# Hybrid encoder trunk on eight cores: the FFN in two passes of 1024 tokens

## The chip, the cores and the metric

The kernel runs on the 8 cores of one Trainium2 chip. Each core computes 3 of the 24 sequences by itself, and the time is that of the slowest core, in device microseconds (us). Engines are named as in the profile: PE (TensorE matmul, PEld its weight loads), DVE (VectorE), ACT (ScalarE), POOL (GpSimd) and SP (SyncE, which here only issues DMAs).

## What is computed

Every sequence (2048 tokens of 1024 features) goes through one layer: RMSNorm, an input projection, retention heads beside an S5 state space, an output projection and a residual add. Then comes the part that the change touches, the gated FFN with a centred convolution of width 3 between the up-projection and the activation, and the final RMSNorm:

```python
z = h @ w_up                                   # (2048, 1024) @ (1024, 2 * 2816)
zp = jnp.pad(z, ((0, 0), (1, 1), (0, 0)))
z = zp[:, :-2] * conv_w[0] + zp[:, 1:-1] * conv_w[1] + zp[:, 2:] * conv_w[2] + conv_b
val, gate = jnp.split(z, 2, axis=-1)
x = x + (jax.nn.gelu(gate) * val) @ w_down     # (2048, 2816) @ (2816, 1024)
return _rms_norm(x, norm_final)
```

## The kernel before

The program is five instruction streams, one for each engine, written out by hand in order, with a wait on a semaphore wherever one needs another. The FFN is `sp_ffn`, `pool_ffn`, `act_ffn`, `dve_ffn` and `pe_ffn`. z is kept transposed: the 128 partitions are channels and the free axis is tokens. The 2816 value channels and the 2816 gate channels are 22 tiles each (`NCT`).

**Units.** Tokens are cut into 5 windows of 410 (`WIN`, the last has 408), held in `GROUPS` of 2, 2 and 1. A unit is one channel tile c in one window w, so a sequence has 110 of them; a group runs over c and, inside, over its windows. The units of a sequence use two sets of buffers in turn (`k % 2`): two PSUM banks for z (value and gate) in banks 0 to 3, two SBUF tiles `acc` and one `glb`. For the convolution each window reads one column more on either side, so a matmul has 409 to 412 columns. In one unit

- PE computes the value half (8 matmuls, L1558) and then the gate half (8 more). For each half it first waits for `v_c2`, DVE's last reading of that bank two units back.
- ACT evicts each half from PSUM with the middle tap as scale and the bias (L855) and then runs Gelu (L836) of the unit before this one. The first eviction waits for `g_aT` of two units back, when `acc` is free.
- DVE adds the left tap of value and of gate (L1239) and then the right tap of value and of gate (L1244).
- POOL multiplies Gelu(gate) by value into `aT` (L640, and L642 where the window runs over the end of the ring of 1024 tokens).

**Down-projection.** When two units of the next group have been issued, PE runs `down` for the tiles of 128 tokens that are complete (6, 6 and 4 of them), 44 matmuls of 512 columns each (L1543), in PSUM banks 4 to 7. DVE adds the residual (L1222), ACT squares (L843), POOL makes the reciprocal root (`rstd`, L567 and L569) and DVE scales into `yo` (L1227); SP stores `yo`.

**Loads.** The up-weights come in 11 pairs of channel tiles (`wup`, 1 MB each), once for each group, into `NWU` = 3 buffers. Pair n may be loaded when PE is done with pair n - 3 (`load_wup`). SP issues in one order: pair 0 during the output projection; at the start of the FFN pairs 1 and 2, then all of `wdn` (5.6 MB), three tiles of `x1` and `nfbc`, and pair 3 behind them. In `sp_norm_ahead` it loads x tiles of the next sequence, with `nmixb` behind the first, and then waits for the last `g_aT` before `wv`.

Of the kernel before, what the change touches and what calls it, by code (L numbers as in the profile page):

```python
# [100 lines left out]
def emit(nc, counts):  # L101
# [38 lines left out]
    with contextlib.ExitStack() as st:  # L140
        big = st.enter_context(nc.sbuf_tensor("big", [128, CAP // 2], BF16))
        ph = [st.enter_context(nc.psum_tensor("ph%d" % i, [128, 1024], F32)) for i in range(4)]
# [100 lines left out]
        xt = [at(132.5 + 4 * i, 4096, F32) for i in range(NX)]  # L243
        hbs = [at(152.5 + 2 * i, 2048) for i in range(2)]
        nmixb = at(156.5, 4096, F32)
        junk = at(160.5, 2048)
        wv = at(162.5, 8192, BF16, "p (k n) -> p k n", k=8)
        wu = at(170.5, 8192, BF16, "p (k n) -> p k n", k=8)
        WSm = [at(130 + 16 * i, 16384, BF16, "p (g r k m) -> p g r k m", g=16, r=2, k=2) for i in range(2)]
# [36 lines left out]
        wup = [at(kb, 8192, BF16, "p (k v n) -> p k v n", k=8, v=2) for kb in (152.5, 132.5, 140.5)]
        nfbc = at(148.5, 4096, F32)
        M.top = MBASE + 160 * 1024 + 512
        acc = [[M.alloc(WIN * 4, F32) for vg in range(2)] for sl in range(2)]
        glb = [M.alloc(WIN * 4, F32) for _ in range(2)]  # L290
        M.top = MBASE + 170 * 1024 + 512
        yo = [M.alloc(4096, F32) for _ in range(2)]
        junk3 = M.alloc(2048)
# [36 lines left out]
        a_ss3, g_rs3, v_yo, st_y = sig("a_ss3"), sig("g_rs3"), sig("v_yo"), [sig("st_y%d" % i, 16) for i in range(2)]  # L330
# [15 lines left out]


# [4 lines left out]
        def sp_program(sync):  # L352
# [28 lines left out]
            sync.wait_ge(*st_y[0][NSEQ - 1, 14])  # L381
            sync.wait_ge(*st_y[1][NSEQ - 1, 15])


        def sp_norm_ahead(sync, s):
            if s > 0:
                sync.wait_ge(*p_z[s - 1, GROUPS[-1][-1], NCT - 1, 1])
            for i in range(NX):
                sync.dma_start(out=xt[i], in_=x_d[s, i * 128:(i + 1) * 128, :]).then_inc(*l_xt[i](s, i))
                if i == 0:  # L390
                    sync.dma_start(out=nmixb, in_=nmix_d.partition_broadcast(128)).then_inc(*l_nm(s))
            if s > 0:
                sync.wait_ge(*g_aT[s - 1, GROUPS[-1][-1], NCT - 1])
            else:
# [58 lines left out]
        def sp_outproj(sync, s):  # L453
            for i in range(17):
# [4 lines left out]
                if i == 2:  # L459
# [3 lines left out]
                    load_wup(sync, s, 0, 0)  # L463
# [5 lines left out]
        def load_wup(sync, s, gi, cp):  # L469
            n = gi * NPAIR + cp  # L470
            if n >= NWU:
                pg, pc = divmod(n - NWU, NPAIR)
                sync.wait_ge(*p_z[s, GROUPS[pg][-1], pc * 2 + 1, 1])
            elif s == 0 and n == 0:
                sync.wait_ge(*cv_up[NPAIR - 1, 1])
            sync.dma_start(out=wup[n % NWU].rearrange("p k v n -> p (k v n)"), in_=wU[:, cp * 4096:(cp + 1) * 4096]).then_inc(*l_wup[n % NWU](s, n))

        def sp_ffn(sync, s):
# [12 lines left out]
            def store_y(gi):  # L491
                for i in TILES[gi]:
                    sync.wait_ge(*v_yo[s, i])
                    sync.dma_start(out=y_d[s, i * 128:(i + 1) * 128, :], in_=yo[i % 2]).then_inc(*st_y[i % 2](s, i))
                    if i + 3 < 16:
                        load_x1(i + 3)

            for gi in range(len(GROUPS)):
                for cp in range(1 if gi == 0 else 0, NWU):
                    load_wup(sync, s, gi, cp)  # L500
                if gi == 0:
                    if s == 0:
# [1160 lines left out]
```

## Time and profile before

| | us |
|---|---|
| time before, median of 2 (3148.36 to 3154.37) | 3151.37 |
| profiled execution | 3152.64 |
| span of its slowest core (core 5) | 3151.0 |
| spans of the 8 cores | 3130.2 to 3151.0 |
| PE busy | 2645.4 (84%) |
| DVE busy | 1942.1 (62%) |
| ACT busy | 1280.5 (41%) |
| POOL busy | 924.9 (29%) |
| mean granted TensorE clock, core 5 | 0.939 |

The span is that from the first to the last instruction of a core. PE's busy time is made of matmuls whose ends are modelled, so it can hide short waits; where a pace matters it is read from the distance between starts. All times on the trace are from the start of the span. The FFN of the three sequences begins at 723, 1688 and 2648 us.

### The profile page before, as it was taken

How to read it: one execution, taken by the hardware profiler on the slowest of the kernel's cores; microseconds unless marked ns; L12 is line 12 of the kernel's file. 1: busy time of each engine (PE TensorE's matmuls, PEld its weight loads, DVE VectorE, ACT ScalarE, POOL GpSimd, SP SyncE). 2: the span in 40 equal slices, each digit the busy share in tenths (PEclk: the TensorE clock that was granted, in tenths of full speed). 3: DMA queues.
4: the chain of work that ended last, by engine and by line, in shares of the span. 5: the costliest groups of instructions: out<-in, count | busy, mean ns of one | idle time of the engine just before them, and what ended most of it. 6: DMA issues, size and time to landing. Idle time of an engine off the chain costs nothing.

```text
span 3151.0 us, 46072 instructions; the slowest of 8 cores (3130.2 to 3151.0 us)
## 1 busy us (share of the span) xinstructions
PE 2645.4 (84%) x14664; PEld 1356.1 (43%) x14664; DVE 1942.1 (62%) x2896; ACT 1280.5 (41%) x2099; POOL 924.9 (29%) x1041
## 2 busy tenths in 40 slices
PE   0279887679999998978589999998988679999998
PEld 0245443334444444533254444444534344444444
DVE  7944977246737564688446737654597536746744
ACT  1244234535525343323555525433414445534523
POOL 3001455212313222154322313222155322313312
PEclk9789998789999999999799999999999889999999
DMA  9347464976222245200557222243300368322242
GB/s 108 79 117 183 60 78 89 119 235 214 93 98 90 81 151 176 75 24 18 95 171 263 81 94 94 81 161 143 115 27 24 70 139 271 116 91 97 81 143 78
DMA packets 125257, 356.48 MB, mean 113 GB/s; under 512 B 12928, under 2 KB 59648, under 8 KB 109184
## 3 DMA queue, kind: packets, MB, share of 16 engines
q1 hardware_dynamic: 85488, 317.38, 32.2%
q0 software_dynamic: 39536, 36.16, 9.1%
q8 instruction: 125, 2.05, 0.3%
q14 instruction: 108, 0.88, 0.1%
HBM read 321.55 MB, written 86.49 MB: 129 GB/s over the span
## 4 chain that ended last, share of the span: by engine, by line
PE 52%; DVE 17%; issue 10%; ACT 9%; DMA 5%; POOL 4%; SPq 1%; another core or an unknown queue 1%; DVEq 0%; ACTq 0%; POOLq 0%
PE ph L1543 14%; PE ph L1558 14%; PE ph L1393 6%; PE ph L1518 4%; ACT big L855 4%; PE ph L1345 3%; POOL big L640 2%; DVE big L1000 2%; PE ph L1314 2%; DMA big<-s5taps_s 2%; DVE big L1244 2%; DMA big<-x 2%; DVE big L1239 2%; DVE big L1174 1%; DVE big L1171 1%
## 5 line engine op out<-in xcount | busy, mean ns | idle before, releaser
L1558 PE MATMUL ph<-big 128*128 128x412 bf16 (+2 forms) x5280 | 981.1, 340 | 50.9 <-DVE big L1244 33.0
L1558 PEld LDWEIGHTS ph<-big 128*128 128x128 bf16 x5280 | 499.6, 98 | 531.4 <-issue 174.0
L855 ACT ACTIVATE big<-ph,big 128x410 f32<-128x410 f32 (+1 forms) x660 | 424.5, 692 | 444.4 <-POOL big L640 324.4
L1239 DVE SCALAR_TENSOR_TENSOR big<-ph,big 128x410 f32<-128x410 f32 (+2 forms) x660 | 406.5, 644 | 261.4 <-ACT big L855 260.5
L640 POOL TENSOR_TENSOR big<-big 128x410 bf16<-128x410 f32 (+2 forms) x330 | 319.1, 967 | 667.6 <-ACT big L836 667.6
L1393 PE MATMUL ph<-big 128*128 128x512 bf16 x1920 | 468.2, 393 | 4.1 <-DVE big L1120 4.1
L1543 PE MATMUL ph<-big 128*128 128x512 bf16 x2112 | 457.3, 379 | 0.0
L1244 DVE SCALAR_TENSOR_TENSOR big<-ph,big 128x410 f32<-128x410 f32 (+1 forms) x660 | 391.3, 635 | 0.0
L1543 PEld LDWEIGHTS ph<-big 128*128 128x128 bf16 x2112 | 206.7, 98 | 248.4
L1393 PEld LDWEIGHTS ph<-big 128*128 128x128 bf16 x1920 | 189.9, 101 | 218.4 <-issue 39.5
L604 POOL TENSOR_TENSOR big<-big 128x512 bf16<-128x512 f32 x96 | 146.5, 1526 | 443.9 <-DVE big L1120 441.5
L567 POOL TENSOR_SCALAR big<-big 128x1 f32<-128x1 f32 x144 | 39.5, 274 | 695.3 <-ACT big L843 422.6
L843 ACT ACTIVATE big<-big 128x1024 bf16<-128x1024 f32 x48 | 50.8, 1057 | 390.7 <-DVE big L1222 390.7
L1518 PE MATMUL ph<-big 128*128 128x512 bf16 x768 | 175.9, 384 | 23.9 <-DMA big<-wO_s 21.5
L1222 DVE TENSOR_TENSOR big<-ph,big 128x512 f32<-128x512 f32 x96 | 61.8, 686 | 209.7 <-PE ph L1543 209.7
L836 ACT ACTIVATE big<-big 128x410 f32<-128x410 f32 (+1 forms) x330 | 179.0, 542 | 17.2 <-DVE big L1244 17.2
L1120 DVE TENSOR_TENSOR big<-ph,big 128x512 f32<-128x512 f32 x192 | 131.2, 684 | 41.6 <-PE ph L1393 39.6
L1227 DVE SCALAR_TENSOR_TENSOR big<-big 128x1024 f32<-128x1024 f32 x48 | 64.2, 1338 | 122.7 <-POOL big L569 122.7
L1200 DVE TENSOR_TENSOR big<-ph,big 128x512 f32<-128x512 f32 x96 | 64.2, 689 | 104.0 <-PE ph L1518 56.2
L1518 PEld LDWEIGHTS ph<-big 128*128 128x128 bf16 x768 | 74.1, 99 | 108.4 <-issue 29.6
L1314 PE MATMUL ph<-big 128*128 128x512 bf16 x384 | 100.3, 410 | 24.4 <-ACT big L712 21.7
L1273 PE MATMUL ph<-big 128*128 128x128 bf16 x128 | 14.1, 308 | 121.5 <-DVE big L1000 121.5
(179 smaller groups left out, 3088.7 us busy)
## 6 DMA issues: line engine op xcount, KB each, us to landing
big<-wU_s SPq DMA_DIRECT2D x99, 1024.0 KB, 4.9
big<-x SPq DMA_DIRECT2D x96, 512.0 KB, 5.7
x_s<-big SPq DMA_DIRECT2D x48, 512.0 KB, 3.7
big<-x_s SPq DMA_DIRECT2D x48, 512.0 KB, 4.1
y<-big SPq DMA_DIRECT2D x48, 512.0 KB, 2.9
big<-wD_s SPq DMA_DIRECT2D x3, 5632.0 KB, 27.8
big<-wI_s SPq DMA_DIRECT2D x24, 512.0 KB, 3.7
big<-s5sum_s SPq DMA_DIRECT2D x6, 2048.0 KB, 13.5
```

Source lines behind the costliest of these rows:

```text
L604: gpsimd.tensor_tensor(out=dst[:, tsl], in0=r1[rr], in1=r2[rr], op=ALU.add).then_inc(*g_rot(s, h, which, ui))
L640: inst = gpsimd.tensor_tensor(out=aT[:, c, a % RING:a % RING + cut - a], in0=glb[k % 2][:, 0:cut - a], in1=acc[k % 2][0][:, 0:cut - a], op ...
L836: scalar.activation(out=glb[k % 2][:, 0:b - a], in_=acc[k % 2][1][:, 0:b - a], func=AF.Gelu_apprx_tanh).then_inc(*a_gl(s, w, c))
L855: scalar.activation(out=acc[k % 2][vg][:, 0:b - a], in_=pbf((k % 2) * 2 + vg)[:, off:off + b - a], func=AF.Identity, scale=cw[:, ch, 1:2], ...
L1120: vector.tensor_tensor(out=dst[ui % 2], in0=pbf((h * 20 + n) % 4), in1=table[:, tb * 512:(tb + 1) * 512], op=ALU.mult).then_inc(*v_r(s, h, n))
L1239: vector.scalar_tensor_tensor(out=A_[:, lo:n], in0=pbf((k % 2) * 2 + vg)[:, off + lo - 1:off + n - 1], scalar=cw[:, vg * NCT + c, 0:1], in ...
L1244: vector.scalar_tensor_tensor(out=A_[:, 0:hi_], in0=pbf((k % 2) * 2 + vg)[:, off + 1:off + 1 + hi_], scalar=cw[:, vg * NCT + c, 2:3], in1= ...
L1314: inst = tensor.matmul(pbf(2 + t % 2), lhsT=hT[:, kt, t * 128:(t + 1) * 128], rhs=wv[:, kt, :], start=kt == 0, stop=kt == 7)
L1393: inst = tensor.matmul(pbf((h * 20 + n) % 4), lhsT=w, rhs=hT[:, kt, tb * 512:(tb + 1) * 512], start=kt == 0, stop=kt == 7)
L1518: inst = tensor.matmul(pbf(b * 2 + hf), lhsT=mixT[:, kt, i * 128:(i + 1) * 128], rhs=wo[:, kt, hf * 512:(hf + 1) * 512], start=kt == 0, st ...
L1543: inst = tensor.matmul(pbf(4 + (i % 2) * 2 + hf), lhsT=aT[:, c, p:p + 128], rhs=wdn[:, c, hf * 512:(hf + 1) * 512], start=c == 0, stop=c = ...
L1558: inst = tensor.matmul(pbf((k % 2) * 2 + vg)[:, 0:z1 - z0], lhsT=wup[n % NWU][:, kt, vg, (c % 2) * 128:(c % 2 + 1) * 128], rhs=h2T[:, kt, ...
```

## The change

The FFN runs over two passes of 1024 tokens in place of five windows of 410. A unit is now one channel tile of one pass: 44 units u in a sequence, u from 0 to 21 in the first pass, 22 to 43 in the second. Each has 32 matmuls of 512 columns (value and gate, 8 slices of the contraction, two halves) and uses four PSUM banks: banks 0 to 3 for even u, 4 to 7 for odd u. There is no column more on either side. What the convolution needs across the seam is carried: DVE copies the last column of z in the first pass (`zlast`, then `zcarry`), POOL copies the last column of the unfinished convolution (`cpart`), and the second pass puts both in with one small copy and two small adds on DVE.

ACT's evictions, DVE's taps and Gelu have 1023 to 1025 elements in place of 410. Gelu is done in place in `acc`, so `glb` goes. POOL's product is one instruction and the small copy in the first pass, and three instructions in the second (1, 128 and 896 tokens: token 1023, tile 8, which has a buffer `aTx` of its own, and the rest).

`down` runs for 7 tiles behind unit 22 and for 9 tiles at the end, in the PSUM banks that the units use as well. `NWU` is 2. The result of the final norm is made in place in `x1` and stored from there, so a load of `x1` waits for the store three tiles back. `nmixb` is loaded behind the last `g_aT` of the sequence. The diff, cut to its core:

```diff
-WIN = 410
-WINDOWS = [(a, min(a + WIN, L)) for a in range(0, L, WIN)]
-GROUPS = [(0, 1), (2, 3), (4,)]
-TILES = [range(0, 6), range(6, 12), range(12, 16)]
-RING = 1024
+HALF = 1024
+TILES = [range(0, 7), range(7, 16)]
+LASTU = 2 * NCT - 1
-NWU = 3
+NWU = 2
...
+        def down_bank(i):
+            return 0 if i == 7 else 6 if i % 2 == 0 else 4
...  sp_norm_ahead
-                if i == 0:
-                    sync.dma_start(out=nmixb, in_=nmix_d.partition_broadcast(128)).then_inc(*l_nm(s))
             if s > 0:
+                sync.wait_ge(*g_aT[s - 1, LASTU])
+            sync.dma_start(out=nmixb, in_=nmix_d.partition_broadcast(128)).then_inc(*l_nm(s))
...  sp_ffn
+            load_wup(sync, s, 1)
+            sync.dma_start(out=wdn, in_=wD.rearrange("(c p) n -> p c n", p=128)).then_inc(*l_wdn(s))
+            for i in range(3):
+                load_x1(i)
+            sync.dma_start(out=nfbc, in_=nfin_d.partition_broadcast(128)).then_inc(*l_nfb(s))
+            for n in range(NWU, NPAIR + NWU):
+                load_wup(sync, s, n)
+            store_y(0)
+            for n in range(NPAIR + NWU, 2 * NPAIR):
+                load_wup(sync, s, n)
...  pool_ffn
+            for u in range(2 * NCT):
+                p, c = divmod(u, NCT)
+                A_ = acc[u % 2]
+                gpsimd.wait_ge(*a_gl[s, u])
+                if p == 0:
+                    gpsimd.tensor_tensor(out=aT[:, c, 0:HALF - 1], in0=A_[:, 1, 0:HALF - 1], in1=A_[:, 0, 0:HALF - 1], op=ALU.mult).then_inc(*g_cp(s, u))
+                    gpsimd.tensor_copy(out=cpart[:, c, :], in_=A_[:, :, HALF - 1]).then_inc(*g_aT(s, u))
+                else:
+                    gpsimd.tensor_tensor(out=aT[:, c, HALF - 1:HALF], in0=A_[:, 1, 0:1], in1=A_[:, 0, 0:1], op=ALU.mult)
+                    gpsimd.tensor_tensor(out=aTx[:, c, :], in0=A_[:, 1, 1:129], in1=A_[:, 0, 1:129], op=ALU.mult)
+                    if c == 0:
+                        for i in TILES[0]:
+                            rstd(gpsimd, a_ss3[s, i], g_rs3(s, i), 4, i)
+                        gpsimd.wait_ge(*p_dn[s, TILES[0][-1]])
+                    gpsimd.tensor_tensor(out=aT[:, c, 0:HALF - 128], in0=A_[:, 1, 129:HALF + 1], in1=A_[:, 0, 129:HALF + 1], op=ALU.mult).then_inc(*g_aT(s, u))
...  act_ffn
+                for vg in range(2):
+                    ch = vg * NCT + c
+                    scalar.wait_ge(*p_z[s, u, vg])
+                    if vg == 0 and u >= 2:
+                        scalar.wait_ge(*g_aT[s, u - 2])
+                    scalar.activation(out=acc[u % 2][:, vg, p:p + HALF], in_=ph[u % 2 * 2 + vg], func=AF.Identity,
+                                      scale=cw[:, ch, 1:2], bias=cb[:, ch:ch + 1]).then_inc(*a_z(s, u, vg))
+                if u > 0 and u != NCT + 1:
+                    gelu(u - 1)
+                if u == NCT:
+                    gelu(u)
+                    squares(0)
...  dve_ffn, second loop over vg (the first is copy of cpart where p == 1, then the left tap of value and of gate)
+                    if p == 1:
+                        vector.tensor_tensor(out=A_[:, vg, 1:2], in0=A_[:, vg, 1:2], in1=zcarry[:, c, vg:vg + 1], op=ALU.add).then_inc(*v_add(s, u, vg))
+                        vector.wait_ge(*v_add[s, u, vg])
+                    vector.wait_ge(*v_c1[s, u, vg])
+                    if p == 0:
+                        vector.scalar_tensor_tensor(out=A_[:, vg, 0:n], in0=z[:, 1:HALF], scalar=cw[:, ch, 2:3],
+                                                    in1=A_[:, vg, 0:n], op0=ALU.mult, op1=ALU.add).then_inc(*v_c2(s, u, vg))
+                        vector.tensor_copy(out=zlast[:, c, vg:vg + 1], in_=z[:, HALF - 1:HALF]).then_inc(*v_zl(s, u, vg))
+                    else:
+                        vector.scalar_tensor_tensor(out=A_[:, vg, 0:HALF], in0=z, scalar=cw[:, ch, 2:3],
+                                                    in1=A_[:, vg, 0:HALF], op0=ALU.mult, op1=ALU.add).then_inc(*v_c2(s, u, vg))
+                if u == NCT - 1:
+                    vector.wait_ge(*v_zl[s, u, 1])
+                    vector.tensor_tensor(out=zcarry, in0=zlast, in1=cw[:, :, 0].rearrange("p (v c) -> p c v", v=2), op=ALU.mult).then_inc(*v_zc(s))
+                    vector.wait_ge(*g_aT[s, u])
+                    vector.wait_ge(*v_zc[s])
+                if u == NCT:
+                    finish(0)
...  pe_ffn
+            for u in range(2 * NCT):
+                p, c = divmod(u, NCT)
+                n = u // 2
+                if u % 2 == 0:
+                    tensor.wait_ge(*l_wup[n % NWU][s, n])
+                for vg in range(2):
+                    if u == NCT + 1:
+                        tensor.wait_ge(*v_x2[s, 5 + vg])
+                    elif u >= 2:
+                        tensor.wait_ge(*v_c2[s, u - 2, vg])
+                        if u - 2 < NCT:
+                            tensor.wait_ge(*v_zl[s, u - 2, vg])
+                    for kt in range(8):
+                        for hf in range(2):
+                            inst = tensor.matmul(ph[u % 2 * 2 + vg][:, hf * 512:(hf + 1) * 512], lhsT=wup[n % NWU][:, kt, vg, (c % 2) * 128:(c % 2 + 1) * 128],
+                                                 rhs=h2T[:, kt, p * HALF + hf * 512:p * HALF + (hf + 1) * 512], start=kt == 0, stop=kt == 7)
+                    inst.then_inc(*p_z(s, u, vg))
+                if u == NCT:
+                    down(0)
+            down(1)
```

## Rows read from the trace of the kernel before

**Rows 1.** Page, part 4: the chain that ended last, shares by engine.
```profile
PE 52%; DVE 17%; issue 10%; ACT 9%; DMA 5%; POOL 4%; SPq 1%; another core or an unknown queue 1%; DVEq 0%; ACTq 0%; POOLq 0%
```

**Rows 2.** Groups by form, PE: operation, shape, xcount | busy us, mean ns | idle before.
```profile
L1558 PE MATMUL ph<-big 128*128 128x412 bf16 x3168 | 588.6, 339 | 26.6 <-DVE big L1244 20.1
...
L1543 PE MATMUL ph<-big 128*128 128x512 bf16 x2112 | 457.3, 379 | 0.0
```

**Rows 3.** Timeline, PE, third FFN: start us, duration us, operation xcount [idle before].
```profile
2647.93 13.96 PE L1558 MATMUL ph<-big 128*128 128x411 bf16 x64 [1.37 <-ACT big L821]
2662.97 126.37 PE L1558 MATMUL ph<-big 128*128 128x411 bf16 x672 [1.08 <-DVE big L1244]
2789.18 57.14 PE L1543 MATMUL ph<-big 128*128 128x512 bf16 x264
...
2855.15 18.76 PE L1558 MATMUL ph<-big 128*128 128x412 bf16 x96 [3.23 <-DVE big L1244]
...
3104.52 38.15 PE L1543 MATMUL ph<-big 128*128 128x512 bf16 x176
```

**Rows 4.** Timeline of one unit in the first group, engines other than PE.
```profile
2693.36 1.28 ACT L855 ACTIVATE big<-ph,big 128x410 f32<-128x410 f32 x2 [1.29 <-POOL big L640]
2694.16 1.23 DVE L1239 SCALAR_TENSOR_TENSOR big<-ph,big 128x410 f32<-128x410 f32 x2 [0.68 <-ACT big L855]
2694.53 0.54 ACT L836 ACTIVATE big<-big 128x410 f32<-128x410 f32 x1
2695.22 1.06 POOL L640 TENSOR_TENSOR big<-big 128x410 bf16<-128x410 f32 x1 [1.95 <-ACT big L836]
...
2696.37 1.28 ACT L855 ACTIVATE big<-ph,big 128x410 f32<-128x410 f32 x2 [1.29 <-POOL big L640]
```

**Rows 5.** Groups by form: the same operations at other sizes, and very small ones.
```profile
L640 POOL TENSOR_TENSOR big<-big 128x410 bf16<-128x410 f32 x198 | 209.0, 1056 | 421.7 <-ACT big L836 421.7
...
L604 POOL TENSOR_TENSOR big<-big 128x512 bf16<-128x512 f32 x96 | 146.5, 1526 | 443.9 <-DVE big L1120 441.5 <-PE ph L1447 2.3
...
L569 POOL TENSOR_TENSOR big<-big 128x1 f32<-128x1 f32 x144 | 84.9, 590 | 21.3
...
L1227 DVE SCALAR_TENSOR_TENSOR big<-big 128x1024 f32<-128x1024 f32 x48 | 64.2, 1338 | 122.7 <-POOL big L569 122.7
...
L640 POOL TENSOR_TENSOR big<-big 128x204 bf16<-128x204 f32 x66 | 40.8, 618 | 123.3 <-ACT big L836 123.3
...
L802 ACT ACTIVATE big<-ph 128x1024 bf16<-128x1024 f32 x24 | 23.1, 1023 | 2.8 <-PE ph L1492 2.7
...
L797 ACT ACTIVATE big<-ph 128x512 bf16<-128x512 f32 x24 | 14.1, 603 | 52.5 <-PE ph L1478 52.5
...
L893 DVE SCALAR_TENSOR_TENSOR big<-big 128x1 f32<-128x1 f32 x1 | 0.2, 159 | 0.1
```

**Rows 6.** Timeline, SP's DMA issues at the start of the third FFN.
```profile
2648.12 17.89 SPq L489 DMA_DIRECT2D big<-x_s  x3
2666.06 1.32 SPq L507 DMA_DIRECT2D big<-nfin_r  x1
2667.48 31.96 SPq L476 DMA_DIRECT2D big<-wU_s  x4
```

**Rows 7.** DMA issues of the stretch 2667.4 to 2667.9: KB, us to landing.
```profile
big<-wU_s SPq DMA_DIRECT2D x1, 1024.0 KB, 17.8
```

**Rows 8.** DMA issues of the whole run: xcount, KB each, median us to landing.
```profile
big<-wU_s SPq DMA_DIRECT2D x99, 1024.0 KB, 4.9
...
big<-nmix_r SPq DMA_DIRECT2D x3, 512.0 KB, 6.5
...
big<-nfin_r SPq DMA_DIRECT2D x3, 512.0 KB, 16.7
```

**Rows 9.** Stretches: us, busy PE PEld DVE ACT POOL, granted clock, DMA share, GB/s.
```profile
2647.90:2652.00 4.10, 4.07 (x13) 1.80 (x13) 0.27 (x1) 0.70 (x1) 0.00 (x0) 0.50 0.81 256
...
2856.00:2866.00 10.00, 10.00 (x52) 5.26 (x51) 7.06 (x12) 5.47 (x11) 3.46 (x5) 0.90 0.26 94
```

More of the change, by code:

```diff
@@ L141, in emit @@
         big = st.enter_context(nc.sbuf_tensor("big", [128, CAP // 2], BF16))
[L142 removed]
+        pall = st.enter_context(nc.psum_tensor("ph", [128, 4096], F32))
+        ph = [pall[:, i * 1024:(i + 1) * 1024] for i in range(4)]
         M = Mem(big, CAP)
@@ L242, in emit @@
         AHEAD = 2
[L243 to L249, printed above, removed]
+        xt = [at(144.5 + 4 * i, 4096, F32) for i in range(NX)]
+        hbs = [at(160.5 + 2 * i, 2048) for i in range(2)]
+        nmixb = at(164.5, 4096, F32)
+        junk = at(168.5, 2048)
+        wv = at(170.5, 8192, BF16, "p (k n) -> p k n", k=8)
+        wu = at(132, 8192, BF16, "p (k n) -> p k n", k=8)
+        WSm = [at(kb, 16384, BF16, "p (g r k m) -> p g r k m", g=16, r=2, k=2) for kb in (0, 146)]
         M.top = MBASE + 120 * 1024
@@ L282, in emit @@
         x1 = [at(120 + 4 * i, 4096, F32) for i in range(3)]
-        aT = at(0, NCT * RING * 2, BF16, "p (c t) -> p c t", c=NCT)
+        aT = at(0, NCT * HALF * 2, BF16, "p (c t) -> p c t", c=NCT)
+        aTx = at(132, NCT * 256, BF16, "p (c t) -> p c t", c=NCT)
         wdn = at(44, NCT * 2048, BF16, "p (c n) -> p c n", c=NCT)
         h2T = at(88, 32768, BF16, "p (k t) -> p k t", k=8)
[L286 to L293, printed above, removed]
+        wup = [at(kb, 8192, BF16, "p (k v n) -> p k v n", k=8, v=2) for kb in (152.5, 144.5)]
+        nfbc = at(137.5, 4096, F32)
+        junk3 = at(141.5, 2048)
+        acc = [at(160.5 + 8.125 * i, 8320, F32, "p (v t) -> p v t", v=2) for i in range(2)]
+        zlast = at(177, 176, F32)[:, 0:44].rearrange("p (c v) -> p c v", c=NCT)
+        zcarry = at(177.25, 176, F32)[:, 0:44].rearrange("p (c v) -> p c v", c=NCT)
+        cpart = at(177.5, 176, F32)[:, 0:44].rearrange("p (c v) -> p c v", c=NCT)
         c_cst, c_pool, c_et = sig("c_cst"), sig("c_pool"), sig("c_et")
@@ L1530, in pe_ffn, with down @@
             tensor.wait_ge(*a_h2T[s, 15])
-            def down(gi):
-                for i in TILES[gi]:
+            def down(p):
+                for i in TILES[p]:
+                    first = i == TILES[p][0]
                     if i == 0:
                         tensor.wait_ge(*l_wdn[s])
-                    if i >= 2:
+                    if first:
+                        tensor.wait_ge(*v_c2[s, NCT - 1 if p == 0 else LASTU - 1, 1])
+                        if p == 0:
+                            tensor.wait_ge(*v_zl[s, NCT - 1, 1])
+                    elif i == TILES[p][1]:
+                        tensor.wait_ge(*v_c2[s, NCT - 1 if p == 0 else LASTU, 1])
+                    else:
@@ L1563, in pe_ffn @@
-            down(len(GROUPS) - 1)
+            for u in range(2 * NCT):
+                p, c = divmod(u, NCT)
+                n = u // 2
+                if u % 2 == 0:
+                    tensor.wait_ge(*l_wup[n % NWU][s, n])
+                for vg in range(2):
+                    if u == NCT + 1:
[11 more added lines that the diff above has]
+                    down(0)
```

188 lines of the change are left out of this document (60 added, 128 removed).

## Prediction

> **What bounds the kernel now.** I read the page's chain first: PE holds 52% of it and the rest is spread [rows 1], so PE is the engine to look at, but it doesn't yet say whether PE is paced by its own columns. The groups by form say that it isn't in the up-projection: 3168 matmuls of 412 columns are busy 588.6 us, 186 ns each, while 2112 of 512 columns take 457.3 us, 216 ns each [rows 2]. By the column that is 0.451 against 0.423 ns. The timeline of the third FFN gives the pace: 672 matmuls, 42 units, from 2662.97 to 2789.18, or 3.005 us for a unit [rows 3]; sixteen matmuls of 411 columns at 0.423 ns would be 2.78 us.
>
> The timeline of one unit shows what sets 3.01 [rows 4]. ACT's two evictions start at 2693.36, Gelu at 2694.53 (1.17 later), POOL's product at 2695.22 (0.69 later), and the next pair of evictions at 2696.37 (1.15 later), released by POOL. These three legs are a closed loop: the value eviction needs `acc`, which POOL frees, POOL needs Gelu, and Gelu stands behind both evictions in ACT's stream. 1.17 + 0.69 + 1.15 = 3.01 us. So the up-projection is bound by the round ACT, ACT, ACT, POOL, and PE waits some 0.2 us in each unit, most of it hidden in its modelled ends. The down-projection is bound by PE: 264 matmuls in 57.14 us with no idle before them [rows 3].
>
> The third FFN lasts from 2647.93 to 3104.52 + 38.15 = 3142.67, so 494.7 us [rows 3].
>
> **PE's own work after.** At 216 ns a matmul [rows 2] a unit of 32 is 6.91 us, 44 units are 304.1 us and the 704 matmuls of `down`, unchanged in number, are 152.1 us; together 456.2 us. That holds if no other engine needs more than 6.91 us for a unit.
>
> **The loop after.** Each leg grows by some 614 elements a pass. ACT: 603 ns at 512 and 1023 ns at 1024 [rows 5] are 0.82 ns an element, so 0.50 us more for each of its three instructions. Evictions to Gelu becomes 1.17 + 1.01 = 2.18 us, Gelu to POOL 0.69 + 0.50 = 1.19. POOL: 1056 ns at 410 and 618 at 204 [rows 5] are 2.13 ns an element with some 0.19 fixed, so 2.4 us for 1023. In the first pass the small copy adds about 0.2 and the handover 0.09: 2.18 + 1.19 + 2.4 + 0.3 = 6.05 us. In the second pass POOL has three instructions, 1025 elements at 2.13 and three times 0.19, so 2.75: the loop is 2.18 + 1.19 + 2.75 + 0.09 = 6.2 us. Both are below 6.91, by 0.9 and 0.7 us. The bounds: the fastest is a loop that never shows, and the slowest is that nothing is fixed and the whole 3.01 grows with the elements, 3.01 x 1024 / 410 = 7.5 us and the small instructions on top. Between them lies POOL at L604's rate, 1526 ns for 512 elements [rows 5], 2.98 an element: the loop is then 6.8 and, with up to 0.59 for the one-element product (L569's mean [rows 5]), 7.1 us. I take the two-size line, since the same instruction gave both its points, beside the same DVE work.
>
> **DVE after.** Two left taps start 1.23 us apart from end to end, about 0.6 each [rows 4]; 1024 elements in SBUF took 1.34 us [rows 5]. Four taps are between 4.9 and 5.4. The small ones are two copies in the first pass, and a copy and two adds that are waited for in the second; the nearest row is 159 ns [rows 5], so 0.3 to 0.8 us. DVE needs 5.3 to 6.2 us a unit, below 6.91. Taking both left taps first puts one wait inside: the gate tap must wait for the gate's eviction. Counting from the end of a unit's gate matmuls: eviction to 1.2, left gate tap to 2.5, right taps to 5.4 with the adds. PE needs the value banks again at 6.9, so 1.5 to 3 us are spare and that order costs nothing. Were that cover gone, each unit would lose the excess.
>
> The adds read two operands from SBUF and stand where POOL is at its product (2.3 to 5.1 on the same count). In rows 4 DVE's taps, one operand from PSUM, ran 1.23 us for two whether POOL was busy or not [rows 4]; an add is not in the FFN of before, so its price is unknown, between 0.16 and the rest of POOL's instruction, some 2 us. The Trainium skill (SBUF — State Buffer, on the shared port pair) says that a VectorE instruction with two SBUF inputs and a GpSimd instruction that reads SBUF exclude each other for the whole instruction. By that rule the second add would wait until 5.1 and the right gate tap would end near 6.4; without it, at 5.4. Either way it ends before the next left tap's operand is there (6.3 to 6.9), so I charge nothing, and keep the full exclusion as a rival.
>
> **Weights at the start.** With two buffers in place of three, the third pair can't be ordered ahead of `wdn`. Before, SP was held at the three `x1` loads until 2666.06, `nfbc` went at 2666.06 and the next weights at 2667.48 [rows 6]; these landed 17.8 us later [rows 7], at 2685.3. After, one weight load of 1 MB fewer stands in front. `wdn`, three `x1`, two weight loads and `nfbc`, 9.5 MB, are through at 2666.06 + 16.7 [rows 8] = 2682.8 from about 2649, so 1 MB is 3.6 us. SP comes to the third pair at about 2664, PE is done with the first (which the load waits for) at 2647.93 + 2.8 + 13.8 = 2664.5 (2.8 is the slow start, below), and the load lands near 2664.5 + 17.8 = 2682.3. PE wants it after two pairs, 2647.93 + 2.8 + 27.6 = 2678.3. So PE stalls about 4 us here; between 0 (if it lands as quickly as the later ones) and 7. I take 4.3. Later loads have 13.8 us each and an empty queue.
>
> The clock: at the start of the FFN the granted clock is 0.50 for 4.1 us, the lower of its two levels (1.2 GHz, against 2.4), behind short PE work with gaps [rows 9]. The first 64 matmuls take 13.96 us [rows 3] where 64 x 411 x 0.423 ns are 11.1: 2.8 us lost before, and after. Behind the 3.23 us gap at 2855 it was 0.90 over ten microseconds [rows 3, 9], 1 us lost. I put 1.5 us on the new stall.
>
> **Seams and end.** Before, PE had a gap of 3.23 us one unit pair behind the first `down` [rows 3]; after, unit 23 needs only `v_x2` of tiles 5 and 6, and DVE's two adds of tile 6 are covered by the value half of the unit. At the end the product of unit 43 comes late: gate eviction, three taps, Gelu and POOL, 1.2 + 4.2 to 5.2 + 1.1 + 2.85, 9.4 to 10.4 us behind the last unit, while tile 7's last channel wants it at 42 x 0.216 = 9.1. That is 0.3 to 1.3 us; I take 1.0. `nmixb` now goes behind that product and takes 6.5 us [rows 8]; DVE's two normalisations of the next sequence stand ahead of tile 7's add in its stream, and tile 9 needs that add. It's a close call, 0 to 1 us for two sequences; 0.3. A store from `x1` and the load behind it have three tiles, 3 x 44 x 0.216 = 28 us, and cost nothing as long as both together stay below that.
>
> **Sum.** 456.2 + 2.8 + 4.3 + 1.5 + 1.0 + 0.3 = 466.1 us for an FFN, against 494.7: 28.6 less, three times, 86 us. The profiled execution took 3152.6 (span 3151.0), the median is 3151.4, so they stand for each other. 3151 - 86 = 3065 us.
>
> **Rivals.**
> 1. No stall on the third pair: 3 x 5.8 less, 3048 us. For it: the median of all weight loads is 4.9 us [rows 8]. Against: this one is ordered into the burst [rows 6, 7].
> 2. The loop of ACT and POOL still sets the pace. It decides from 6.91 us a unit on; 0.1 us over it costs 132 x 0.1 = 13 us. At 7.1 in the second pass it's 66 x 0.2 = 13 more, 3078; at 7.3 everywhere 3117. For it: the same loop binds now, Gelu is behind both evictions still, and POOL is slower in L604.
> 3. DVE's small adds lose their wait to POOL: if DVE and POOL exclude each other for all of POOL's 2.85 us, DVE needs 5.6 + 2.85 = 8.45 in each unit of the second pass, 66 x 1.54 = 102 us, 3167: not faster. It decides from 1.3 us lost a unit. The Trainium skill's rule above is what would do it. Against it: the overlap that I count is 1 us.
> 4. The other side: fixed costs don't exist, the loop is 7.5 with 0.25 (first pass) and 0.5 (second) on top, 7.9 us; 132 x 1.0 = 131 us, 3196, and slower by over 2% from 8.05 us on. From 7.56 us on nothing is won. Against: the two sizes of POOL and of ACT in rows 5.
>
> **Chances.** Forecast 0.58; rival 1 0.09; rival 2 0.16 (0.03 of it still over 2% faster); rival 3 0.09; rival 4 0.08 (0.05 of it slower by over 2%). 2% is about what a measurement of this kernel can tell from no change: faster is below 3088, slower above 3214. Faster 0.58 + 0.09 + 0.03 = 0.70; slower 0.05; within 2% 0.25. The range runs from rival 1 with 2 ns less for each of the 4224 matmuls (3040) to rival 2 at 7.25 (3110). It leaves out rivals 3 and 4 and the tail of 2, 0.20.
>
> **What would show it.** Unit starts on PE 6.91 us apart with no idle released by DVE; ACT's value eviction released by POOL at some 5 us behind the gate matmuls, ahead of the next gate half; one gap of about 4 us released by the weights' DMA some 30 us into each FFN; POOL's product near 2.4 us and the adds near 0.2. An FFN of 466 us. It's wrong if PE waits for L1244's successor in each unit, if POOL's product is over 3 us, or if DVE has no idle time in the second pass.

## The result and the profile after

| | before | after |
|---|---|---|
| median of all executions, us | 3154.07 (3151.37 in the runs shown ahead) | 3070.04 |
| median of the executions that count below | 3153.8 | 3068.9 |
| ratio, 95% interval | | 0.9732 [0.9722, 0.9742] |
| profiled execution, slowest core's span, us | 3151.0 | 3062.1 (core 2) |
| third FFN, us | 494.7 | 462.4 |

The change makes the kernel 2.7% faster: 85 us by the medians, 89 by the spans. Some executions of every kernel run at a lower granted clock on one half of the chip and take longer; the ratio, the spans and all times below leave these slow ones out.

The page of the changed kernel, its chain and the two PE groups that answer to those of [rows 1] and [rows 2]:

```profile
PE 67%; DVE 13%; DMA 6%; issue 6%; ACT 4%; SPq 2%; POOL 1%; another core or an unknown queue 1%; DVEq 0%; ACTq 0%; POOLq 0%
...
L1576 PE MATMUL ph<-big 128*128 128x512 bf16 x4224 | 926.4, 383 | 14.6 <-DMA big<-wU_s 10.5
...
L1559 PE MATMUL ph<-big 128*128 128x512 bf16 x2112 | 457.3, 379 | 4.5 <-POOL big L643 4.5
```

PE's share of the chain went from 52% to 67%, ACT's from 9% to 4% and POOL's from 4% to 1%: the round over ACT and POOL is off the path. No idle before the up-projection's matmuls is released by DVE any more. What is left comes from the weights' DMA and from one late product. (On three other cores the profile puts the gap behind the first four units of the first FFN, 4.2 to 5.4 us, down to DVE's small copy; it stands in the same place as this core's 6.89 us, and is gone with the edit of `wdn` below.)

The timeline of PE in the three FFNs of the changed kernel, the third in full (start, duration, operation, count, idle before):

```profile
720.99 30.70 PE L1576 MATMUL ph<-big 128*128 128x512 bf16 x128 [1.37 <-ACT big L821]
758.58 134.28 PE L1576 MATMUL ph<-big 128*128 128x512 bf16 x608 [6.89 <-DMA big<-wU_s]
...
1114.95 76.56 PE L1559 MATMUL ph<-big 128*128 128x512 bf16 x354 [1.50 <-POOL big L643]
...
1659.93 30.56 PE L1576 MATMUL ph<-big 128*128 128x512 bf16 x128 [1.37 <-ACT big L821]
1692.48 133.07 PE L1576 MATMUL ph<-big 128*128 128x512 bf16 x608 [1.99 <-DMA big<-wU_s]
...
2047.65 76.56 PE L1559 MATMUL ph<-big 128*128 128x512 bf16 x354 [1.49 <-POOL big L643]
...
2591.41 30.74 PE L1576 MATMUL ph<-big 128*128 128x512 bf16 x128 [1.37 <-ACT big L821]
2623.78 131.39 PE L1576 MATMUL ph<-big 128*128 128x512 bf16 x608 [1.63 <-DMA big<-wU_s]
2755.00 66.64 PE L1559 MATMUL ph<-big 128*128 128x512 bf16 x308
2821.48 145.20 PE L1576 MATMUL ph<-big 128*128 128x512 bf16 x672
2966.54 9.22 PE L1559 MATMUL ph<-big 128*128 128x512 bf16 x42
2977.26 76.56 PE L1559 MATMUL ph<-big 128*128 128x512 bf16 x354 [1.50 <-POOL big L643]
```

These answer to [rows 3]. The second pass has 21 units (672 matmuls) in 2966.54 - 2821.48 = 145.06 us: 6.91 us a unit with no idle in it. Before, the same work stood in units of 3.01 us for 410 tokens, 7.5 for 1024. The third FFN ends at 2977.26 + 76.56 = 3053.82, 462.4 us after its start; the first takes 1114.95 + 76.56 - 720.99 = 470.5 us and the second, in the same way, 464.3.

The timeline of one unit of the second pass, engines other than PE and SP:

```profile
2902.75 1.21 ACT L847 ACTIVATE big<-ph,big 128x1024 f32<-128x1024 f32 x1 [2.88 <-POOL big L643]
...
2904.62 1.21 ACT L847 ACTIVATE big<-ph,big 128x1024 f32<-128x1024 f32 x1 [0.66 <-PE ph L1576]
2905.73 1.05 ACT L831 ACTIVATE big<-big 128x1025 f32<-128x1025 f32 x1
...
2906.92 0.19 POOL L637 TENSOR_TENSOR big<-big 128x1 bf16<-128x1 f32 x1 [4.26 <-ACT big L831]
2907.06 0.46 POOL L638 TENSOR_TENSOR big<-big 128x128 bf16<-128x128 f32 x1
2907.13 0.40 DVE L1236 TENSOR_TENSOR big<-big 128x1 f32<-128x1 f32 x1
2907.47 2.09 POOL L643 TENSOR_TENSOR big<-big 128x896 bf16<-128x896 f32 x1
...
2908.90 0.67 DVE L1236 TENSOR_TENSOR big<-big 128x1 f32<-128x1 f32 x1
2909.65 1.21 ACT L847 ACTIVATE big<-ph,big 128x1024 f32<-128x1024 f32 x1 [2.88 <-POOL big L643]
```

This is the unit of [rows 4] at its new size. POOL still releases the value eviction (2909.65), but then the gate eviction waits for PE: that wait is the sign that PE has taken over. Run without it, the gate eviction could follow the value eviction by 1.11 us, as Gelu follows the gate eviction; it follows by 1.87. So the round is 6.91 - 0.76 = 6.15 us in the second pass. In the first pass two value evictions of the third FFN start at 2704.89 and 2711.79, with the gate eviction 2.03 behind the first of them, so by the same reckoning the round is 6.90 - 0.92 = 5.98 us.

### The profile page after: what moved, and what is told of

Same layout as the page of the kernel before. It is cut to its first block, busy times and chain, and to the rows that moved or that the text cites. A ratio compares the mean times of both kernels' runs of the same rounds, so it can differ in the third digit from the quotient of the medians.

```text
span 3062.1 us, 40409 instructions; the slowest of 8 cores (3044.8 to 3062.1 us)
## 1 busy us (share of the span) xinstructions
PE 2587.1 (84%) x13608; PEld 1270.7 (41%) x13608; DVE 1904.7 (62%) x2437; ACT 1153.9 (38%) x1505; POOL 905.1 (30%) x975
## 4 chain that ended last, share of the span: by engine, by line
PE 67%; DVE 13%; DMA 6%; issue 6%; ACT 4%; SPq 2%; POOL 1%; another core or an unknown queue 1%; DVEq 0%; ACTq 0%; POOLq 0%
PE ph L1576 28%; PE ph L1559 14%; PE ph L1398 6%; PE ph L1523 5%; PE ph L1319 3%; PE ph L1350 3%; DVE big L993 2%; DMA big<-s5taps_s 2%; DMA big<-wU_s 2%; DVE big L1167 2%; DVE big L1164 1%; PE ph L1506 1%; DVE big L1170 1%; DMA big<-x 1%; DVE big L1162 1%
## 5 line engine op out<-in xcount | busy, mean ns | idle before, releaser
L1576 PE MATMUL ph<-big 128*128 128x512 bf16 x4224 | 926.4, 383 | 14.6 <-DMA big<-wU_s 10.5
L1576 PEld LDWEIGHTS ph<-big 128*128 128x128 bf16 x4224 | 416.0, 99 | 523.7 <-issue 34.1
L847 ACT ACTIVATE big<-ph,big 128x1024 f32<-128x1024 f32 x264 | 318.0, 1206 | 501.0 <-PE ph L1576 172.9
L1398 PE MATMUL ph<-big 128*128 128x512 bf16 x1920 | 465.2, 391 | 4.1 <-DVE big L1113 4.1
L1230 DVE SCALAR_TENSOR_TENSOR big<-ph,big 128x1023 f32<-128x1023 f32 x264 | 337.9, 1282 | 202.2 <-ACT big L847 202.0
L1559 PE MATMUL ph<-big 128*128 128x512 bf16 x2112 | 457.3, 379 | 4.5 <-POOL big L643 4.5
L1559 PEld LDWEIGHTS ph<-big 128*128 128x128 bf16 x2112 | 206.3, 98 | 254.6 <-issue 7.0
L1398 PEld LDWEIGHTS ph<-big 128*128 128x128 bf16 x1920 | 189.2, 100 | 217.1 <-issue 37.0
L634 POOL TENSOR_TENSOR big<-big 128x1023 bf16<-128x1023 f32 x66 | 155.8, 2360 | 363.6 <-ACT big L831 363.6
L1523 PE MATMUL ph<-big 128*128 128x512 bf16 x768 | 175.4, 383 | 25.1 <-DMA big<-wO_s 22.7
L1244 DVE SCALAR_TENSOR_TENSOR big<-ph,big 128x1024 f32<-128x1024 f32 x132 | 169.5, 1284 | 23.9 <-DVE big L1236 23.9
L1240 DVE SCALAR_TENSOR_TENSOR big<-ph,big 128x1023 f32<-128x1023 f32 x132 | 167.0, 1274 | 0.0
L1113 DVE TENSOR_TENSOR big<-ph,big 128x512 f32<-128x512 f32 x192 | 131.2, 684 | 41.1 <-PE ph L1398 38.3
L831 ACT ACTIVATE big<-big 128x1023 f32<-128x1023 f32 (+1 forms) x132 | 138.2, 1047 | 38.7 <-DVE big L1244 38.7
L643 POOL TENSOR_TENSOR big<-big 128x896 bf16<-128x896 f32 x66 | 137.5, 2084 | 0.0
L1523 PEld LDWEIGHTS ph<-big 128*128 128x128 bf16 x768 | 73.9, 99 | 109.4 <-issue 30.3
```

The lines of the kernel that those rows point to most:

```text
L634: gpsimd.tensor_tensor(out=aT[:, c, 0:HALF - 1], in0=A_[:, 1, 0:HALF - 1], in1=A_[:, 0, 0:HALF - 1], op=ALU.mult).then_inc(*g_cp(s, u))
L643: gpsimd.tensor_tensor(out=aT[:, c, 0:HALF - 128], in0=A_[:, 1, 129:HALF + 1], in1=A_[:, 0, 129:HALF + 1], op=ALU.mult).then_inc(*g_aT(s, u))
L831: scalar.activation(out=acc[u % 2][:, 1, 0:n], in_=acc[u % 2][:, 1, 0:n], func=AF.Gelu_apprx_tanh).then_inc(*a_gl(s, u))
L847: scalar.activation(out=acc[u % 2][:, vg, p:p + HALF], in_=ph[u % 2 * 2 + vg], func=AF.Identity, scale=cw[:, ch, 1:2], bias=cb[:, ch:ch + ...
L1230: vector.scalar_tensor_tensor(out=A_[:, vg, p + 1:p + 1 + n], in0=z[:, 0:n], scalar=cw[:, ch, 0:1], in1=A_[:, vg, p + 1:p + 1 + n], op0=AL ...
L1240: vector.scalar_tensor_tensor(out=A_[:, vg, 0:n], in0=z[:, 1:HALF], scalar=cw[:, ch, 2:3], in1=A_[:, vg, 0:n], op0=ALU.mult, op1=ALU.add). ...
```

## Experiments

### Half the product, in the kernel before

```diff
-                    cut = min(b, (a // RING + 1) * RING)
-                    inst = gpsimd.tensor_tensor(out=aT[:, c, a % RING:a % RING + cut - a], ...)
-                    if cut < b:
-                        inst = gpsimd.tensor_tensor(out=aT[:, c, 0:b - cut], ...)
+                    a0, n2 = a % RING, (b - a) // 2
+                    if a0 + n2 > RING:
+                        a0 = 0
+                    inst = gpsimd.tensor_tensor(out=aT[:, c, a0:a0 + n2], in0=glb[k % 2][:, 0:n2], in1=acc[k % 2][0][:, 0:n2], op=ALU.mult)
```

> The kernel before, but POOL's product writes only the first half of each window (205 of 410 elements; the other half of aT is left as it was), nothing else changed. My theory: before, the round eviction, eviction, Gelu, product set 3.01 us a unit while PE needed 2.78 of its own. The product goes from 1.06 to 0.62 us, the round to 2.57, and PE's own columns take over: units 2.78 us apart, some 0.22 to 0.30 us less for each of 330 units, 72 to 90 us, ratio 0.971 to 0.977. The rival, that the matmuls of 412 columns were simply slower by the column and the product was off the path: units stay 3.01 apart, ratio 1.00.

This kernel leaves out half of every product, so it doesn't compute the layer; it serves only to time the round.

Measured: ratio 0.9751 [0.9695, 0.9807], times 3076.3 to 3080.2 against 3147.7 to 3169.6 for the kernel before. PE's timeline of this run, third FFN:

```profile
2609.82 117.49 PE L1558 MATMUL ph<-big 128*128 128x411 bf16 x672 [0.64 <-DVE big L1244]
2727.15 57.14 PE L1543 MATMUL ph<-big 128*128 128x512 bf16 x264
```

42 units in 2727.15 - 2609.82 = 117.33 us, 2.79 us each, where [rows 3] have 3.005 with every matmul the same. PE's matmuls of 411 columns weren't slow; they waited. The reading of [rows 4], a round of ACT and POOL that sets the pace, is shown: half a product on a 29% busy engine is worth 2.5% of the kernel, give or take 0.6%.

### The two orders, put into the kernel before

```diff
-                    for vg in range(2):
-                        A_ = acc[k % 2][vg]
                         vector.wait_ge(*v_c1[s, w, c, vg])
...
-                    if k > 0:
-                        gelu(gi, k - 1)
+                        if vg == 0 and k > 0:
+                            gelu(gi, k - 1)
```

The first edit joins DVE's two loops over value and gate into one: left and right tap of value, then of gate.

> The kernel before, windows of 410 and all its work, with two orders changed: DVE does left and right tap of value and then of gate, and ACT does Gelu of the unit before between the two evictions. My theory: this breaks the round that bound it. From rows of before, the new rounds are gate eviction, two gate taps, Gelu: 0.69 + 0.1 + 1.19 + 0.1 + 0.54 = 2.6 us, and value eviction, Gelu, product: 0.59 + 0.69 + 1.15 = 2.4 us, both under PE's 2.78. So a unit is 2.78 to 2.80 us and the time 3075 to 3080, ratio 0.975 to 0.977, as with the product halved, without any change of tile size. The rival, that only larger instructions help: 3.0 us a unit, ratio 1.00 or above.

Measured: ratio 0.979 [0.9774, 0.9805], medians 3084.5 against 3151.0, a gain of 67 us where 72 to 77 were expected. PE's timeline of this run, one stretch of the first FFN and then the third:

```profile
765.18 97.25 PE L1556 MATMUL ph<-big 128*128 128x411 bf16 x544 [4.85 <-DMA big<-wU_s]
...
2609.27 130.44 PE L1556 MATMUL ph<-big 128*128 128x411 bf16 x736 [1.37 <-ACT big L821]
2739.55 57.14 PE L1541 MATMUL ph<-big 128*128 128x512 bf16 x264
...
2805.12 119.01 PE L1556 MATMUL ph<-big 128*128 128x412 bf16 x672 [2.83 <-DVE big L1242]
2923.96 57.14 PE L1541 MATMUL ph<-big 128*128 128x512 bf16 x264
```

The first group's 46 units take 130.28 us with the slow start (2.8) in them, 2.77 each, against 3.005 before [rows 3]; the second group's 42 take 118.84, 2.83 each. So an edit of two places, with the windows, the buffers and all the work as they were, gives 67 us of the 85. A part of what is missing from the expectation is the 4.85 us above: at the faster pace the first FFN waits for weights even with three buffers. Why a unit of the second group takes 2.83 and not 2.77 was not looked for; DVE's four taps are 2.6 us busy of it, so DVE is near its limit here as well. Which of the two edits does more isn't shown either, as they were only run together.

The changed kernel has fewer seams (the gap of 2.83 us above is one), no columns of overlap, and 216 ns for 512 columns, which is slightly less by the column than 2.79 us for sixteen times 411. These terms are of the right size for the rest, but they weren't measured one by one.

### More work on POOL, in the changed kernel

```diff
                 gpsimd.wait_ge(*a_gl[s, u])
+                gpsimd.tensor_tensor(out=pscr[u % 2][:, 0:512], in0=A_[:, 1, 0:512], in1=A_[:, 0, 0:512], op=ALU.mult)
```

The scratch tile `pscr` is added for it.

> The changed kernel with one more product of 512 elements on POOL in each unit, written to a scratch tile; it needs about 0.19 + 512 x 2.13 ns = 1.28 us. My theory: the round ACT, ACT, Gelu, POOL has 0.83 us to spare in the first pass and 0.67 in the second; with 1.28 more it binds again, at 6.08 + 1.28 = 7.36 and 6.24 + 1.28 = 7.52 us a unit against 6.91. That is 66 x 0.45 + 66 x 0.61 = 70 us more, about 3140 us, ratio near 0.995. The rival, that PE paces a unit with far more to spare than that: no difference to the changed kernel, ratio 0.973.

Measured: 3113.9 us in a single execution, so without an interval. That is 45 us over the changed kernel's median, and its span of 3112.3 is 50 over the 3062.1 of the profiled execution, which was the changed kernel's fastest; 70 were expected. PE's timeline, third FFN:

```profile
2655.62 91.92 PE L1578 MATMUL ph<-big 128*128 128x512 bf16 x416 [0.51 <-DMA big<-wU_s]
2747.76 42.94 PE L1578 MATMUL ph<-big 128*128 128x512 bf16 x192 [0.23 <-DVE big L1244]
2792.19 66.64 PE L1561 MATMUL ph<-big 128*128 128x512 bf16 x308 [1.50 <-DVE big L1244]
2858.67 55.70 PE L1578 MATMUL ph<-big 128*128 128x512 bf16 x256
2914.64 7.07 PE L1578 MATMUL ph<-big 128*128 128x512 bf16 x32 [0.28 <-DVE big L1246]
...
2958.71 7.07 PE L1578 MATMUL ph<-big 128*128 128x512 bf16 x32 [0.27 <-DVE big L1246]
2966.05 7.07 PE L1578 MATMUL ph<-big 128*128 128x512 bf16 x32 [0.28 <-DVE big L1246]
...
3013.11 10.66 PE L1561 MATMUL ph<-big 128*128 128x512 bf16 x42 [2.98 <-DVE big L1246]
3025.77 78.25 PE L1561 MATMUL ph<-big 128*128 128x512 bf16 x354 [2.01 <-POOL big L645]
```

Once the round binds, units are 7.34 us apart in the second pass, and the value evictions of the first pass 7.19 (2771.22 and 2778.41), where 7.52 and 7.36 were expected. Both are over by 0.2: the rounds of the changed kernel are 0.1 shorter than I had put in, and POOL instructions in a row overlap by 0.1. But the round doesn't bind from the first unit on. The first eight units of the second pass are (2914.64 - 2858.67) / 8 = 7.00 us apart, and the first 13 behind the wait for weights in the first pass (2747.76 - 2655.62) / 13 = 7.09, so some lead is used up before PE has to wait. The slower pace costs some 10 us in this FFN and not 23. At the ends of the passes there are 5 us more of gaps (1.50, 2.98, and 2.01 where the changed kernel has 1.50), and the matmuls behind them take 3 us longer (10.66 and 78.25 for 9.22 and 76.56). The mechanism stands; the expectation of 70 charged it to every unit and left out the ends.

> The changed kernel with one more product of 256 elements on POOL in each unit, to a scratch tile: by the run with 512 the rounds are 5.96 + 0.69 = 6.65 us in the first pass and 6.12 + 0.69 = 6.81 in the second. My theory: both are under PE's 6.91, so units stay 6.91 apart and the time that of the changed kernel, 3065 to 3075 us. The rival, that any work more on POOL costs its share: some 25 us more (half of what 512 cost).

This run has half the extra product (256 elements). Measured: 3076.9 us in a single execution, span 3075.2. Its second pass:

```profile
2832.96 145.20 PE L1578 MATMUL ph<-big 128*128 128x512 bf16 x658
2978.69 9.22 PE L1561 MATMUL ph<-big 128*128 128x512 bf16 x42 [0.53 <-DVE big L1246]
2990.39 9.87 PE L1561 MATMUL ph<-big 128*128 128x512 bf16 x44 [2.47 <-POOL big L645]
```

The 21 units take the same 145.20 us as in the changed kernel (some matmul records are missing, the stretch is whole). So 0.7 us more on POOL is free in a unit and 1.3 is not: the spare time lies between, as computed. The time is 8 us over the changed kernel's median and the span 13 over that of its fastest execution. Of these 13, the three FFNs account for 7: the gaps at the end are 3.0, 2.7 and 2.7 us in place of 1.5, and PE's idle on the weights is 15.3 us in all against 10.5. The other 6 lie outside the FFN, where the edit does nothing; executions of the changed kernel differ by 10 us among themselves.

### `wdn` out of the burst

```diff
-            sync.dma_start(out=wdn, in_=wD.rearrange("(c p) n -> p c n", p=128)).then_inc(*l_wdn(s))
             for i in range(3):
                 load_x1(i)
...
             for n in range(NWU, NPAIR + NWU):
                 load_wup(sync, s, n)
+                if n < NWU + 2:
+                    h = n - NWU
+                    sync.dma_start(out=wdn[:, h * 11:(h + 1) * 11, :], in_=wD.rearrange("(c p) n -> p c n", p=128)[:, h * 11:(h + 1) * 11, :]).then_inc(*l_wdn(s, h))
```

PE waits for the second half of `wdn` before the down-projection.

> The changed kernel, with the load of wdn taken out of the burst at the start of the FFN: its two halves are ordered behind the weight pairs 2 and 3. My theory: PE's gap on pair 2 (6.9, 2.0 and 1.6 us in the three sequences) and the slow clock behind it (some 3, 1.7 and 0 us) go, wdn is still there long before the down-projection, and the time falls by 10 to 15 us, ratio 0.968 to 0.970. The rival, that the gap is only moved (pair 3 or 4 late behind the halves, or the down-projection waiting for wdn): no difference, 0.973.

Measured: ratio 0.967 [0.9639, 0.9701], median 3053.2 (3051.8 to 3053.6), 16 us below the changed kernel's median. PE's timeline, third FFN:

```profile
2584.23 160.37 PE L1578 MATMUL ph<-big 128*128 128x512 bf16 x736 [1.37 <-ACT big L823]
2744.44 66.64 PE L1561 MATMUL ph<-big 128*128 128x512 bf16 x308
2810.91 145.20 PE L1578 MATMUL ph<-big 128*128 128x512 bf16 x672
```

All 23 units ahead of the down-projection run with no gap, and the down-projection starts at once. The stall on the third pair was what the burst cost, and it isn't moved to another place. The gain is a little over the 10 to 15 us expected. In the profiled executions the three FFNs take 1377.0 us together, and 1397.2 in the changed kernel: 15 us less are the stalls and the slow clock behind them, and 5 us a quicker start (the first four units of the third FFN take 29.0 us and not 30.7), which wasn't expected. Outside the FFN this execution is 10 us longer, 1674.5 against 1664.9, and it isn't shown why.

### Both orders undone, in the changed kernel

```diff
-                for vg in range(2):
-                    ch = vg * NCT + c
-                    z = ph[u % 2 * 2 + vg]
                     if p == 1:
...
-                if u > 0 and u != NCT + 1:
-                    gelu(u - 1)
+                    if vg == 0 and u > 0 and u != NCT + 1:
+                        gelu(u - 1)
```

> The changed kernel with both orders undone: DVE does left and right tap of value and then of gate, and ACT does Gelu of the unit before between the two evictions. My theory: PE sets 6.91 us a unit and both orders lie in the time that is spare, so there is no difference to the changed kernel: 3065 to 3075 us, ratio 0.972 to 0.975. The rival, that the gain comes from these orders: a unit needs 7.2 us or more, 40 us more, ratio 0.985 or above.

Measured: ratio 0.9702 [0.9643, 0.9761], which takes in the changed kernel's 0.9732; the three times are 3051.7, 3058.1 and 3079.0 us. PE's timeline, third FFN:

```profile
2817.58 145.20 PE L1573 MATMUL ph<-big 128*128 128x512 bf16 x672
2962.62 85.63 PE L1556 MATMUL ph<-big 128*128 128x512 bf16 x396
```

Units are 6.91 us apart as before: inside the passes the orders cost and give nothing, as expected. One thing was not: the nine last tiles now run as one block of 396 matmuls. The 1.50 us gap behind 42 matmuls of the first of them is gone in all three FFNs, 4.5 us. With value's taps first, only two taps stand behind the last gate eviction and not three, and the small adds come before or behind POOL's large product: their median is 0.15 us here, 0.40 in the changed kernel.

### The small adds with one tensor operand

```diff
-                        vector.tensor_tensor(out=A_[:, vg, 1:2], in0=A_[:, vg, 1:2], in1=zcarry[:, c, vg:vg + 1], op=ALU.add)...
+                        vector.tensor_scalar(out=A_[:, vg, 1:2], in0=A_[:, vg, 1:2], scalar1=zcarry[:, c, vg:vg + 1], scalar2=None, op0=ALU.add)...
```

> The changed kernel with the two small adds of the second pass written as tensor_scalar with zcarry as a scalar operand, so that they have one tensor input in SBUF in place of two. The adds took 0.40 and 0.67 us, each ending with POOL's product. If two SBUF inputs are what excludes DVE while POOL reads, they take 0.15 to 0.2 us here, the gap of 1.5 us at the end of each FFN falls to some 0.7, and units stay 6.91 apart. If it's the wait for POOL in itself, or an SBUF access of any kind, they stay at 0.4 and 0.67.

Measured: a single execution of 3056.5 us, from which nothing follows for the time. All adds of the run, and the gap at the end:

```profile
L1236 DVE TENSOR_SCALAR big<-big x132: 203/204/207, 894.4 to 2964.3; 128x1 f32<-128x1 f32 x132
...
2970.02 76.56 PE L1559 MATMUL ph<-big 128*128 128x512 bf16 x354 [0.85 <-POOL big L643]
```

Minimum, median and maximum are 203, 204 and 207 ns, where the changed kernel's adds had 148, 402 and 675. So it is not an access to SBUF of any kind that makes DVE wait for POOL: `zcarry` is still read from there. The gap at the end fell from 1.50 to 0.85, near the 0.7 expected. The edit changes the kind of instruction together with the number of tensor operands; the last section has rows that part the two.

### The three edits together

> The changed kernel with three edits together: wdn's halves behind the weight pairs 2 and 3, both orders undone (value taps and then gate taps, Gelu between the evictions), and the two small adds of the second pass as tensor_scalar with zcarry as a scalar operand. My theory: the time with wdn moved (3053) less the 1.5 us gap at the end of each of three FFNs, 3048 to 3050, ratio 0.966. The rival, that the gap at the end is taken up elsewhere: 3053.

The edits are the three diffs above in one kernel. Measured: ratio 0.966 [0.9645, 0.9676]; its executions took 3042.2, 3043.9 and 3044.1 us, 25 below the changed kernel's median, 9 below the run with `wdn` moved and some 5 below what was expected. The third FFN:

```profile
2575.50 161.59 PE L1575 MATMUL ph<-big 128*128 128x512 bf16 x736 [1.37 <-ACT big L823]
...
2948.44 85.63 PE L1558 MATMUL ph<-big 128*128 128x512 bf16 x396
```

The gap at the end is gone, but the 23 units ahead of the down-projection take 161.6 us where the run with `wdn` moved has 160.4, with a granted clock of 0.50 in the first 4 us and 0.84 in the next, against 0.65 and 1.00 there. The three FFNs together take 1376.1 us, and 1377.0 there. So the gain that was expected from the end of the FFN was lost again at its start, and the 9 us lie outside the FFN, 1666.2 against 1674.5 us, where the two kernels differ in nothing. What they come from isn't shown.

## Why the prediction was right, and where its steps missed

It said 3065 us (3040 to 3110) and 70% for faster by over 2%; 3070 were measured. By its steps:

- **What bound the kernel.** The round of two evictions, Gelu and product: right, shown in two ways, by half the product (2.79 us a unit) and by the two orders (2.77 to 2.83).
- **PE's own work**, 6.91 us a unit: measured 6.91.
- **The loop after**, 6.05 and 6.2 us, from operations at two sizes: the first pass measured 5.98 and the second 6.15, the product of 1023 elements 2.36 us against 2.4, Gelu's and the evictions' growth as put in. Rival 2 fell with the run with 256 elements; the run with 512 shows where it would have held. Rival 4, no fixed costs, fell with the single rows: scaled from 410 elements, the product would be 2.64 us and an eviction 1.73; they are 2.36 and 1.21.
- **DVE's adds and POOL.** The prediction says of [rows 4] that DVE's taps run the same beside POOL's product; the taps in those rows end 0.17 us after it starts. The pair that lies inside it is the right taps (L1244), 1.19 us for two from 2695.30, so the reading holds. The adds do wait for POOL, so here rival 3's mechanism is real, but its size isn't: 0.40 and 0.67 us, 0.8 a unit over their 0.15, where it decides from 1.3. The prediction had left this open and charged nothing; in the passes that held. At the end of the FFN it is 0.65 of the 1.50 us gap.
- **Weights at the start.** The place and the cause are right, shown by the run with `wdn` moved. The term was mis-sized and uneven: 4.3 us expected each time, and on the slowest core 6.89 in the first FFN, 1.99 in the second, 1.63 in the third. The load landed 20.1 us behind its issue in the first and 15.0 in the third, and I had put one value, 17.8, for all. The slow clock behind it, 1.5 expected, is read from the 19 units that follow, 131.2 us at full clock: from start to start they take 134.1 in the first FFN, 132.9 in the second and 131.2 in the third, so it cost 2.9, 1.7 and 0.0 us. In the first FFN the granted clock was 0.50 from 758.5 to 763. Rival 1, no stall, fell; the run with `wdn` moved is what it would have been, 3053 against its 3048.

The load in the first and in the third FFN of the changed kernel, from the stretches 738 to 739 and 2608 to 2609 (KB, us to landing):

```profile
big<-wU_s SPq DMA_DIRECT2D x1, 1024.0 KB, 20.1
...
big<-wU_s SPq DMA_DIRECT2D x1, 1024.0 KB, 15.0
```

- **Seams and end.** No gap behind unit 22 or 23: right. The end was put at 1.0 us, the upper part of 0.3 to 1.3, and measured 1.50, outside: the taps' chain was longer by the adds' wait. `nmixb` was put at 0.3 and costs nothing; DVE waits for it, but PE has no gap there.
- **"That order costs nothing"**, said of both left taps first, missed by a little: together with Gelu's place it costs 1.5 us an FFN at the end, 0.65 of it through the adds' wait, found by undoing both.

The mechanism is the one that was forecast. That the sum came out so close is partly luck: the three FFNs took 470.5, 464.3 and 462.4 us, 465.7 on the mean against 466.1, since a stall that was put too high on the mean (3.5 against 4.3) and a `nmixb` that cost nothing offset a gap at the end that was put too low.

The prediction didn't ask whether the same round could be opened without larger instructions. The two orders do that, and give 67 of the 85 us.

## What to carry to other kernels

When an engine looks busy but its instructions cost more by the column than elsewhere, look for a closed round over buffers: add the start-to-start legs of one unit. If they give the unit's length, the round is the bound, and shortening any leg of it helps, even on an engine that is 29% busy. Larger instructions shorten such a round by their fixed parts, but an order that takes one instruction out of it can do nearly as much, here with two edited places. When a buffer is given up, ask which transfer now stands behind the burst at the start.

## What was not expected of the hardware

DVE and POOL waited for each other where a DVE instruction had two tensor inputs in SBUF and POOL's instruction read SBUF, even if one of the two was of a single element. In the run with 512 elements more, an add of one element:

```profile
2928.23 2.08 POOL L645 TENSOR_TENSOR big<-big 128x896 bf16<-128x896 f32 x1
2929.11 1.22 DVE L1238 TENSOR_TENSOR big<-big 128x1 f32<-128x1 f32 x1
```

The product ends at 2930.31 and the add at 2930.33, 1.22 us for one element; 0.15 us is the shortest seen. The taps, with one input in PSUM, took 1.28 us beside the same products, and the `tensor_scalar` 0.20 always. That it is the operands and not the kind of instruction is seen at a third place: the final scaling on DVE is of the same kind as the taps, but with both tensors in SBUF. It has a median of 1.29 us in the changed kernel, and takes 3.02 where it meets a product that ends 1.94 us after it starts. It works the other way too, as a POOL instruction of one element with a median of 0.57 us takes 1.58 beside such a DVE instruction:

```profile
2825.47 2.08 POOL L643 TENSOR_TENSOR big<-big 128x896 bf16<-128x896 f32 x1
2825.61 3.02 DVE L1218 SCALAR_TENSOR_TENSOR big<-big 128x1024 f32<-128x1024 f32 x1 [2.50 <-POOL big L567]
...
2148.62 1.28 DVE L1056 SCALAR_TENSOR_TENSOR big<-big 128x1024 bf16<-128x1024 f32 x1
2148.75 1.58 POOL L567 TENSOR_TENSOR big<-big 128x1 f32<-128x1 f32 x1
```

This is the rule of the Trainium skill (SBUF — State Buffer, "Who interferes with whom"), and for the small adds the traces agree with it to 0.02 us. The same section counts `tensor_scalar` among the operations that can enter a mode in which they too exclude POOL, where their operands meet its conditions; at one element none of 132 did so here.

Less expected, too, was that what an add loses depends on where it falls in POOL's instruction: 0.25 us behind one product of 128 elements, 0.52 at the tail of the one of 896, 1.07 in its middle. So a rearrangement that seems free can lengthen it.
